# Computing the 24 gate tiles of the second block between its attention heads instead of in the branch stage

**Profiler page.** One profiled execution on the slowest core, in us unless ns is written; L12 is line 12 of the kernel. 1 busy time (PEld: TensorE's weight loads), 2 busy tenths in 40 slices (PEclk: granted clock), 3 DMA queues, 4 the chain that ended last, 5 costly groups with the idle time before them and its releaser, 6 DMA issues. The chain is left out here.

```text
span 4170.2 us, 51860 instructions
## 1 busy us (share of the span) xinstructions
PE 3870.4 (93%) x19691; PEld 3078.7 (74%) x19691; DVE 1905.2 (46%) x2716; ACT 967.5 (23%) x1722; POOL 1967.7 (47%) x834
## 2 busy tenths in 40 slices
PE   5999999999988999899999989899798998999999
PEld 4877788888877878576678777677585544877877
DVE  5344326656638883344425554457304555132200
ACT  3233212222210010333312222100213444112200
POOL 2333342332335564244363433588552120897886
PEclk7999999999999999899999999999888998999999
DMA  7211221211225543222232221334432110343333
GB/s 192 50 47 43 75 52 46 49 44 46 53 65 121 121 106 100 61 61 53 65 76 54 51 56 46 84 92 109 136 73 56 38 32 8 93 115 78 95 92 91
DMA packets 481706, 305.17 MB, mean 73 GB/s; under 512 B 37785, under 2 KB 451874, under 8 KB 480634
## 3 DMA queue, kind: packets, MB, share of 16 engines
q1 hardware_dynamic: 469434, 282.43, 27.8%
q10 hardware_dynamic: 12096, 20.33, 1.4%
HBM read 276.42 MB, written 26.27 MB: 73 GB/s over the span
## 5 line engine op out<-in xcount | busy, mean ns | idle before, releaser
L872 POOL TENSOR_TENSOR whi<-ring,con 128x1024 fp32r<-128x1024 f32 (+1 forms) x415 | 984.6, 2373 | 2147.3 <-DMA ring<-in_w_in 1678.0
L553 PE MATMUL ps<-xT_parts,whi 128*128 128x512 f32 (+2 forms) x2632 | 1008.2, 383 | 74.2 <-DVE hT_parts L2133 37.4
L553 PE MATMUL ps<-hT_parts,whi 128*128 128x512 f32 (+1 forms) x2864 | 1050.3, 367 | 0.0
L874 POOL TENSOR_TENSOR ring_parts<-ring,whi 128x1024 fp32r<-128x1024 f32 (+1 forms) x415 | 985.8, 2375 | 32.5
L553 PE MATMUL ps<-xT_parts,ring_parts 128*128 128x512 f32 (+2 forms) x2600 | 945.7, 364 | 0.0
L553 PE MATMUL ps<-arena_parts,whi 128*128 128x512 f32 (+1 forms) x2344 | 722.3, 376 | 52.9 <-DVE arena_parts L2127 37.3
L1554 ACT ACTIVATE arena<-ps 128x512 f32<-128x512 f32 (+7 forms) x583 | 311.9, 545 | 1782.2 <-PE ps L553 991.9
L553 PE MATMUL ps<-arena 128*128 128x128 f32 (+9 forms) x3292 | 646.8, 341 | 27.9 <-DVE arena L2095 22.3
L553 PEld LDWEIGHTS ps<-xT_parts,whi 128*128 128x128 f32 (+1 forms) x2632 | 500.6, 190 | 179.5 <-issue 62.3
L553 PEld LDWEIGHTS ps<-hT_parts,whi 128*128 128x128 f32 x2864 | 544.5, 190 | 91.9 <-issue 7.8
L553 PEld LDWEIGHTS ps<-arena 128*128 128x128 f32 (+3 forms) x3292 | 438.8, 194 | 181.4 <-issue 123.1
(11 more groups left out here) (166 smaller groups left out, 3557.4 us busy)
## 6 DMA issues: line engine op xcount, KB each, us to landing
ring<-in_w_in SPq DMA_DIRECT2D x504, 256.0 KB, 3.9
arena<-in_w_ada SPq DMA_DIRECT2D x80, 256.0 KB, 6.1
ring<-in_w_up SPq DMA_DIRECT2D x64, 256.0 KB, 4.1
ring<-in_w_down SPq DMA_DIRECT2D x64, 256.0 KB, 3.8
ring<-in_w_out SPq DMA_DIRECT2D x48, 256.0 KB, 3.9
gates_kept<-stage ACTq DMA_DIRECT2D x24, 384.0 KB, 3.9
arena<-gates_kept SPq DMA_DIRECT2D x24, 384.0 KB, 3.8
ring<-in_w_br_attn SPq DMA_DIRECT2D x32, 256.0 KB, 3.8
```

Of the source, the lines that this page charges most:

```text
L553: return nc.tensor.matmul(o, l, r, start=first, stop=last)
L872: v.tensor_tensor(hi, raw, ones[:, 0:m].unsqueeze(1).to_broadcast([P, kt, m]), ALU.mult).then_inc(w_rounded, 1)
L874: v.tensor_tensor(ringR[:, s, 0:kt, 0:m], raw, hi.bitcast(F32), ALU.subtract).then_inc(w_split, 1)
```

**Starting point.**

| | before |
|---|---|
| median of 3 runs | 4177.47 us (4170.13 to 4178.1) |
| the profiled execution, span | 4170.2 us |
| PE (TensorE matmuls) busy | 3870.4 us, 93% |
| PEld (TensorE weight loads) busy | 3078.7 us, 74% |
| DVE (VectorE) busy | 1905.2 us, 46% |
| ACT (ScalarE) busy | 967.5 us, 23% |
| POOL (GpSimd) busy | 1967.7 us, 47% |
| DMA | 305.17 MB, mean 73 GB/s |

**Reference program.**

```python
h = rms_norm(x, norm_mix[layer])
proj = h @ w_in[layer]
aq, ak, av, bq, bk, bv, cq, ckv, cg, mg = jnp.split(proj, points, axis=-1)
...
branches = jnp.stack([oa, ob, oc], axis=0)
y = jnp.einsum('nbsm,nmd->bsnd', branches, w_branch[layer])
gate = jax.nn.sigmoid(mg.reshape(B, S, N_BRANCH, D_MODEL).astype(jnp.float32)).astype(y.dtype)
x = x + jnp.sum(gate * y, axis=2) @ w_out[layer]
h = rms_norm(x, norm_mlp[layer])
x = x + jnp.square(jax.nn.relu(h @ w_up[layer])) @ w_down[layer]
```

**Change tried.** The 24 gate tiles leave the branch stage. In the first three groups of heads each run of 10 units carries one gate tile (units 1 to 4, two of its eight steps each) and the query tile that was there (now units 5 to 8); the last group carries 12 gate tiles, one in three units. ScalarE takes the tanh of each into one of two buffers and issues a DMA that keeps it in DRAM. In the branch stage the 24 branch tiles run alone (12 matmuls each, the loops unrolled), and SyncE reads the gates back, up to four ahead, behind the weight loads. A branch tile now waits for the rounded head outputs of its own branch, row by row, where before it waited for all twelve.

```diff
+        gate_out2 = [hT[:, 2 * j:2 * j + 2, LAT:ALL] for j in range(2)]
+        gate_in2 = [xT[:, 2 * j:2 * j + 2, LAT:ALL] for j in range(4)]
...
-        FILL_AT = [2, 3, 4, 5, 6, 6, 7, 7]
+        GATES2 = 3 * KT
+        TENS = 12
+        def gate_steps(n):
+            if n < 10 * TENS:
+                o = n % 10
+                return [(n // 10, 2 * o - 2 + r) for r in range(2)] if 1 <= o <= 4 else []
+            g, o = divmod(n - 10 * TENS, 3)
+            return [(TENS + g, 3 * o + r) for r in range((3, 3, 2)[o])] if TENS + g < GATES2 else []
+        def query_steps(n):
+            o = n % 10
+            return [2 * o - 10 + r for r in range(2)] if n < 10 * TENS and 5 <= o <= 8 else []
...
+            def gate_in(g):
+                if g >= 4:
+                    sp.wait_ge(acc_row, g - 3)
+                sp.dma_start(gate_in2[g % 4], gate_dram[g, :, 0:LAT].rearrange("p (a n) -> p a n", a=2))\
+                    .then_inc(gin2_landed[g % 4], 16)
...
+            for g in range(GATES2):
+                b, f = divmod(g, KT)
+                src = a["w_branch_2"][0, b][:, f * P:(f + 1) * P]
...
+                if g == 3:
+                    for j in range(2):
+                        sp.wait_ge(gate2_kept[j], 16 * GATES2 // 2)
+                    for j in range(4):
+                        gate_in(j)
+                if g > 3:
+                    gate_in(g)
...
+            def fill(n):
+                for g, k in gate_steps(n):
+                    if k == 0:
+                        pe.wait_ge(w_split, splits.number() + 1)
+                        pe.wait_ge(rs2_ready, NORM0 + 4 + min(g, TENS))
+                        pe.wait_ge(gate2_tanh, g)
+                    fill_step(k)
+                for k in query_steps(n):
+                    if k == 0:
+                        pe.wait_ge(w_split, splits.number() + 1)
+                        pe.wait_ge(gate2_tanh, n // 10 + 1)
+                    fill_step(k)
...
-            for b in range(3):
-                with pe.Fori(0, KT // 2) as i, tiles.loop(i, KT // 2, 4), uses.loop(i, KT // 2, 4), splits.loop(i, KT // 2, 4):
-                    for s in range(2):
-                        turned_tile(hP, LAT)
-                        pe.wait_ge(part_lo, parts_made[0])
-                        turned_tile([x[:, 4 * b:4 * b + 4] for x in y2P], LAT, kt=4)
+            for g in range(GATES2):
+                b = g // KT
+                turned_tile([x[:, 4 * b:4 * b + 4] for x in y2P], LAT, kt=4, rows=(part_lo, parts_made[0] - 12 + 4 * b))
...
+                for g in gate_done(n - 1) if n else ():
+                    act.wait_ge(gate2_tanh, g + 1)
+                    nc.scalar.dma_start(gate_dram[g, :, 0:LAT].rearrange("p (a n) -> p a n", a=2),
+                                        gate_out2[g % 2]).then_inc(gate2_kept[g % 2], 16)
+                for g in gate_done(n):
+                    product()
+                    if g >= 2:
+                        act.wait_ge(gate2_kept[g % 2], 16 * (g // 2))
+                    do(gate_out2[g % 2], bank(2).rearrange("p (a n) -> p a n", a=2), ACT.Tanh,
+                       scale=0.5).then_inc(gate2_tanh, 1)
+                    tiles.next()
...
+            for g in range(GATES2):
+                b, f = divmod(g, KT)
                 p = product()
+                dve.wait_ge(gin2_landed[g % 4], 16 * (g // 4 + 1))
+                dve.wait_ge(acc_row, g)
+                pieces = [x.rearrange("p (a n) -> p a n", a=2) for x in (tmp2, bank(2 * p))]
+                release(stt(pieces[0], gate_in2[g % 4], 1.0, pieces[1], ALU.add, ALU.mult))
                 last_read()
                 dst = acc[:, f, 0:LAT]
+                if b == 0:
+                    v.tensor_scalar(dst, tmp2, 0.5, None, ALU.mult).then_inc(acc_row, 1)
+                else:
+                    stt(dst, tmp2, 0.5, dst, ALU.mult, ALU.add).then_inc(acc_row, 1)
+                if b == 2 and f:
                     row_rest2(f - 1)
```

More of the change, by code:

```diff
@@ L500, in two_blocks @@
         fill_kept, gates_turned = sem("fill_kept"), sem("gates_turned")
+        gate2_tanh, gate2_kept = sem("gate2_tanh"), [sem(f"gate2_kept{j}") for j in range(2)]
+        gin2_landed = [sem(f"gin2_landed{j}") for j in range(4)]
         acc_row = sem("acc_row")
@@ L534, in values_before, with gate_done, gate_weights @@
             return max((u["i"] + at) * 5 + k, 0)
-        FILL_AT = [2, 3, 4, 5, 6, 6, 7, 7]
+        GATES2 = 3 * KT
[9 more added lines that the diff above has]
+            return [2 * o - 10 + r for r in range(2)] if n < 10 * TENS and 5 <= o <= 8 else []
+        def gate_done(n):
+            return [g for g, k in gate_steps(n) if k == KT - 1]
+        def gate_weights(g):
+            return MG2 + g * P
         def fill_event(c, i):
@@ L814, in _, with load_gate @@
             sp.wait_ge(rows_kept, 48)
+            def load_gate(g):
+                load(w[:, gate_weights(g):gate_weights(g) + P])
             for i in range(4):
[L816 to L819, removed]
+                for c in range(4):
+                    if i:
+                        load_gate(4 * (i - 1) + c)
+                    if c < 2:
+                        load(w[:, i * P + (AQ, AK)[c]:i * P + (AQ, AK)[c] + P])
+                    else:
+                        load_halves((BQ, CQ2)[c - 2], i)
                 if i == 0:
@@ L826, in _ @@
                     sp.dma_start(wb[:, i % 2, k], bass.AP(r.tensor, r.offset, [[1, P], [1, LAT]])).then_inc(bias_odd if i % 2 else bias_even, 16)
-            for b in range(3):
-                wbr = a["w_branch_2"][0, b]
-                with sp.Fori(0, KT // 2) as i, tiles.loop(i, KT // 2, 4):
-                    for s in range(2):
[L831 to L842, removed]
+            for g in range(TENS, GATES2):
+                load_gate(g)
+            def gate_in(g):
[7 more added lines that the diff above has]
+                if b == 0:
+                    load(src, 4)
+                else:
+                    sp.wait_ge(w_used, tiles.number() + 1 - RING)
+                    v = src.rearrange("(h k p) m -> h p k m", h=2, p=64)
+                    for h in (1, 0):
+                        sp.dma_start(ring[h * 64:(h + 1) * 64, tiles.slot(), 0:4], v[h]).then_inc(w_landed[tiles.slot()], 16)
+                    tiles.next()
[6 more added lines that the diff above has]
+                    gate_in(g)
             for s in range(8):
@@ L902, in _ @@
             split(m=24)
[L903 to L908, removed]
+            split_all(16 + GATES2)
+            with pool.Fori(0, GATES2 // 4) as i, tiles.loop(i, GATES2 // 4, 4), splits.loop(i, GATES2 // 4, 4):
+                for _ in range(4):
+                    split(kt=4)
             split_all(8 + 32 + 32)
@@ L1400, in _ @@
             all_read()
-            fill_steps = [0]
             def scores(n):
@@ L1464, in values, with fill_step @@
                     last.then_inc(pv2, 1)
[L1466 to L1471, removed]
+            def fill_step(k):
                 w = this_tile()
@@ L1477, in fill @@
                     splits.next()
-                fill_steps[0] += 1
+            def fill(n):
[10 more added lines that the diff above has]
+                    fill_step(k)
             mm(bank(1, 96), anti, gates.rearrange("p t m -> p (t m)"), True, True).then_inc(gates_turned, 1)
@@ L1494, in _ @@
                         values(j, kind, g, o, per)
+                fill(n)
                 if i < 3:
-                    for _ in range(FILL_AT.count(m % 10)):
-                        fill(i)
-                    if m % 10 == 8:
+                    if m % 10 == 9:
                         c = fill_event(m // 10, i)
@@ L2015, in _ @@
                 c = fill_event(m // 10, i)
-                if i < 3 and m % 10 == 7:
+                if n % 10 == 0 and 0 < n <= 10 * TENS:
+                    act.wait_ge(ms2_done, NORM0 + 4 + n // 10)
+                    inverse_root(n2rs, n2ln, bank(2), 64).then_inc(rs2_ready, 1)
+                for g in gate_done(n - 1) if n else ():
[8 more added lines that the diff above has]
+                       scale=0.5).then_inc(gate2_tanh, 1)
+                    tiles.next()
+                if i < 3 and m % 10 == 8:
                     product()
@@ L2020, in _ @@
                     tiles.next()
-                if i < 3 and m % 10 == 9:
-                    act.wait_ge(ms2_done, c + 1)
-                    inverse_root(n2rs, n2ln, bank(2), 64).then_inc(rs2_ready, 1)
                 if m == 11:
@@ L2034, in _ @@
             round_rows(y2P, y2, LAT)
[L2035 to L2040, removed]
             def round_row2(f):
-                act.wait_ge(acc_row, f + 1)
+                act.wait_ge(acc_row, 2 * KT + f + 1)
                 do(acc2P[0][:, f], acc[:, f, 0:LAT], ACT.Copy).then_inc(part_hi, 1)
[L2047 to L2050, removed]
+            skip(GATES2)
             for f in range(KT):
```

(18 more changed lines are left out.)

**After the run.** New time over old: 1.0032, so close to no change.

The changed kernel takes 4191.18 us (median of 6 runs, 4185.2 to 4197.07); the kernel before, timed beside it, 4174.54 us (6 runs, 4169.99 to 4185.02). The ratio is 1.0032, 95% interval 1.0016 to 1.0047: slower by about a third of a per cent.

What follows compares the result with a forecast made beforehand. TensorE was taken to bound both the branch and heads stages. From 4177 us, 115 us saved in the branch stage, 123 us added among the heads and 4 us of tanh waits gave 4189 us, range 4150 to 4216.

Steps and rivals of the forecast that it cites:

- 127 us lost among the heads: Heads stage: 123 us added by the moved gate tiles, plus an estimated 4 us of waits on the tanh.
- The waits on ScalarE's tanh cost 4 us: Heads stage: waits on the tanh in ScalarE's queue, estimated to add 4 us.
- The branch stage saves 115 us: Branch stage: 133 us of gate matmuls leave, less 12 us for the last eight rows and 6 us for other costs.
- the 84 us in the sum: Branch stage after the change: 66 us of matmuls, 12 us for last rows, 6 us for start, weight ring, gate reads.
- 4.3 us for each of the last eight rows: Last branch's rows: VectorE's product (0.7 us), addition (1.5 us) and remainder (2.1 us) set about 4.3 us a tile.
- The heads stage gains 133 us of matmuls and 12 us of change-overs, 12 us are hidden and 10 us come back by the clock: 123 us: Heads stage: 145 us of matmuls and some 60 slice changes, less 12 us in TensorE's idleness and 10 us by clock.
- TensorE is the limit in the heads stage: Heads stage: TensorE busy 79.8 of 84 us with query slices, 83.7 of 92 us around the last group.
- The strongest way to the other side: Heads stage: slices fill the chain's waits, clock 1.00, only about 95 us show, near 4157 us; chance of faster 0.34.

**Why the prediction was right.**

The forecast was 4189 us, slower, and 4191 us were measured. Its mechanism holds: the gate tiles moved from one stage that TensorE paces to another, so little was to be won. But that the number came within 2 us is luck. The sum saw 115 us saved in the branch stage and 127 us lost among the heads; 127.4 and 143.2 us were measured. The two errors, of 12 and 16 us, nearly cancelled each other, and the main cause of the measured loss was one that the sum had nearly left out.

**Main cause.** Moving the tiles is by itself a gain; loads of ScalarE's activation tables (ACT_TABLE_LOAD in the trace) turn it into a loss. With the table for logarithm and exponential loaded earlier, and all else as in the changed kernel, the kernel took 4161.28 us, 0.9958 of the time before (0.9942 to 0.9974). As it was changed it took 4191.18 us, 1.0032 (1.0016 to 1.0047). The 30 us between are the price of table loads that stood between TensorE's mean of squares and its next gate tile. Once tanh runs in the stage, the exponential is run from a table that serves the tanh too, as no tanh but the first had a load in front of it, and the logarithm from another; so each inverse root, a logarithm and an exponential, loads two tables of 1.28 us, and TensorE stood still for up to 3.0 us, ten times, 22.3 us in all. With the tanh replaced by a copy no table was loaded, 0.9 us of the waits were left, and the kernel took 4148.39 us. With the loads kept but out of the way 2.5 us were left, although ScalarE still made 30 of its 33 loads in the stage. The stage was 31.3 us shorter by that, of which 19.8 us are the waits. The rest goes with the clock: behind seven of the ten waits matmuls started 0.43 instead of 0.23 us apart, and the granted clock of a group of heads was 0.94 with the waits and 1.00 without.

The Trainium skill, "ScalarE: Activation LUTs", section "Table sets: the hidden batching unit", says that exponential and logarithm are in one set, so that one load does for both; here two were made at each root until the kernel asked for that set itself, and one did then.

That the gate tile begins so soon behind the root has a share in this that no run measured: the changed order leaves two units of heads from the mean of squares to the next tile, where the kernel before left four. Without loads the short distance cost only the 0.9 us of waits. Two other ways out were not run: to leave that distance, and to let TensorE go on after the logarithm, which alone reads the PSUM bank that the gate tile overwrites (the kernel raises the semaphore after the exponential).

Point by point:

- *The waits on ScalarE's tanh cost 4 us.* This was the step that failed. TensorE waited 0.2 us for the tanh itself, and 22.3 us for the inverse roots with their table loads, which cost 30 us in all. The prediction took ScalarE's new work to be 24 more activations and did not ask which functions the stage already used.
- *The branch stage saves 115 us.* It saved 127.4 us (204.72 to 77.35 us). The old stage was 6 us longer than its 864 matmuls of 0.23 us, and the new one 7 us shorter than the 84 us in the sum. The forecast had 4.3 us for each of the last eight rows, from an addition of 1.5 us and a remainder of 2.1 us in the trace of before; four of them took 3.40 us, with an addition of 1.07 and a remainder of 1.77 us, one took 5.55 us, and the last two were made beside the output product. No wait in the trace names the gates read back from DRAM.
- *The heads stage gains 133 us of matmuls and 12 us of change-overs, 12 us are hidden and 10 us come back by the clock: 123 us.* As changed, it grew by 143.2 us; with the loads out of the way by 111.9 us (472.3 against 360.4 us), so that term was 11 us too large. An estimate of the time lost to the clock, the length of a stretch times (1 - granted clock) up to the end of the heads, is 38 us before the change, 28 us as changed and 7 us with the loads out of the way. So the clock gave back the forecast 10 us in the kernel as changed, and 31 us without the waits. The waits (19.8 us) and this estimate (21 us) together are more than the 31.3 us that the stage gained, so they overlap in part.
- *TensorE is the limit in the heads stage.* Mostly borne out: with two of three matmuls of each gate tile left out, 88 us, the stage was 59.3 us shorter, and from one group to the next in the first three 13.0 of 14.7 us showed, although the clock fell there from 0.94 to 0.90. How the missing 29 us divide between the clock and the chain of the heads stays open.
- *The strongest way to the other side: slices fill the waits and the clock holds at 1.00, 4157 us.* This is near to what the kernel takes once the loads are out of the way (4161 us, clock 1.00 in the groups), but by another sum: the heads stage grew by 111.9 us and not by 95, and the branch stage saved more.

What follows the branch stage took 5.3 us longer in the profiled run of the changed kernel, and 3 to 5 us in those of the experiments. No run was made on that. In the first 20 us of that part the granted clock was 0.83 in the changed kernel and 1.00 before, an estimated 3.4 us.

**What to carry to other kernels.**

When work moves into another stage, list the functions that ScalarE runs there beside the ones that come along: here one new function, the tanh, made each logarithm and each exponential of the inverse roots load a table, and the loads cost most where TensorE waited for the very next activation. Ask for a set that serves both functions early, behind an activation that nobody waits for. Matmuls moved between two stages that TensorE paces give back only waits and clock, so look for those two, and for what the move adds, rather than at the matmuls. When a tile waits for another engine's result, keep the distance between the two that the old order had, or price the wait.

**What the runs showed of the hardware that was not expected.**

A table load took 1283 ns each time, and the next activation started 1.30 us after the load had started (3323.36 to 3324.66 us). The Trainium skill, "ScalarE: Activation LUTs", section "What ACT_TABLE_LOAD costs", counts a drain of about 1380 ns on top, about 2.66 us for a switch; in this trace no such drain lies between the load and the next activation, nor ahead of the second load (the logarithm ends at 3325.35, the load starts at 3325.36 us), and the measurement decides.

Leaving out matmuls lowered the granted clock: with a third of the gate tiles' matmuls a group of heads ran at 0.90 where the changed kernel ran at 0.94, and the end of the last group at 0.85 where it ran at 1.00. So in this stage a matmul taken out gave back less than its own time (59.3 of 88 us, in one run).

GpSimd's pass over a 128 x 512 tile of weights took 1.29 us just ahead of the last branch's rows (from 3728.03 us) and 1.74 to 1.76 us beside VectorE's additions and remainders (from 3730.98 us on).
